# The sample's convolution over past tokens, all eight channel blocks on VectorE as products and sums along the innermost axis

**Trace summary.** How to read it: one execution, slowest core, us unless ns; L and a number is a source line. 1 busy time by engine, 2 the same in 40 slices (tenths; PEclk the granted TensorE clock), 3 DMA queues, 4 the chain that set the end, 5 groups by cost and what they waited for, 6 DMA issues and landing times.

```text
span 858.2 us, 17025 instructions; the slowest of 8 cores (855.9 to 858.2 us)
## 1 busy us (share of the span) xinstructions
PE 827.8 (96%) x5704; PEld 469.3 (55%) x5704; DVE 528.4 (62%) x960; ACT 403.6 (47%) x824; POOL 214.7 (25%) x365
## 2 busy tenths in 40 slices
PE   4899999999999999999999999999999999999995
PEld 1446667777765666664444444466664444444542
DVE  3668954776549534574598682177783864346577
ACT  2485444655768305432357644356675830120344
POOL 2610105655220102110275001155632000010032
PEclk9999999999999999999999999999999999999998
DMA  8977734666585998959535969676677349949013
GB/s 215 173 120 143 107 51 65 102 106 111 96 120 85 168 204 154 213 134 203 81 116 148 169 167 195 164 141 107 127 119 178 64 64 190 244 142 161 35 52 146
DMA packets 52824, 115.44 MB, mean 135 GB/s; under 512 B 26162, under 2 KB 30386, under 8 KB 46851
## 3 DMA queue, kind: packets, MB, share of 16 engines
q0 software_dynamic: 17872, 62.96, 48.3%
q1 hardware_dynamic: 34868, 51.39, 19.3%
HBM read 145.95 MB, written 19.65 MB: 193 GB/s over the span
## 4 chain that ended last, share of the span: by engine, by line
PE 90%; DVE 3%; issue 2%; DMA 2%; ACT 1%; POOL 1%; SPq 0%; DVEq 0%; ACTq 0%; POOLq 0%
PE ps L329 51%; PE ps L352 18%; PE ps L340 7%; PE ps L433 4%; PE pst L379 2%; DMA xa<-x_p 2%; PE ps L729 1%; PE ps L632 1%; PE ps L582 1%; PE ps L602 1%; PE ps L601 1%; PE ps L456 1%; PE ps L361 0%; PE ps L403 0%; PE pst L413 0%
## 5 line engine op out<-in xcount | busy, mean ns | idle before, releaser
L329 PE MATMUL ps<-hA,slab 128*128 128x384 bf16 (+1 forms) x1344 | 211.6, 317 | 2.1 <-ACT zr L930 1.4
L329 PE MATMUL ps<-hB,slab 128*128 128x512 bf16 x896 | 198.4, 379 | 0.0
L329 PEld LDWEIGHTS ps<-hA,slab 128*128 128x128 bf16 x1344 | 130.1, 98 | 76.7 <-issue 3.8
L329 PEld LDWEIGHTS ps<-hB,slab 128*128 128x128 bf16 x896 | 86.4, 98 | 102.1 <-issue 2.5
L1368 POOL DMA_DIRECT2D slab<-wslab x52 | 31.0, 599 | 289.7 <-PE ps L329 158.8
L1446 POOL DMA_DIRECT2D rep<-ur x128 | 67.1, 559 | 89.1 <-DVE ur L1173 45.3
L1171 DVE TENSOR_TENSOR ur<-sg,ps 128x384 bf16<-128x384 bf16 (+2 forms) x40 | 23.2, 581 | 60.6 <-PE ps L329 60.6
L352 PE MATMUL ps<-slab,x1T 128*128 128x512 bf16 x256 | 58.5, 379 | 0.0
L329 PE MATMUL ps<-za,slab 128*128 128x384 bf16 (+2 forms) x320 | 58.3, 342 | 0.0
L352 PE MATMUL ps<-slab,mT 128*128 128x512 bf16 x256 | 57.5, 379 | 0.5 <-DVE mT L1302 0.5
L943 ACT ACTIVATE gT<-ps 128x384 bf16<-128x384 f32 (+2 forms) x40 | 20.8, 522 | 79.2 <-PE ps L329 79.1
(11 more groups left out here) (192 smaller groups left out, 1330.7 us busy)
## 6 DMA issues: line engine op xcount, KB each, us to landing
slab<-wslab POOLq DMA_DIRECT2D x46, 1024.0 KB, 14.1
xt<-x_p SPq DMA_DIRECT2D x16, 512.0 KB, 14.1
S0f<-sgla SPq DMA_DIRECT2D x16, 512.0 KB, 12.9
gss<-S0f SPq DMA_DIRECT2D x16, 512.0 KB, 7.0
y_p<-xt SPq DMA_DIRECT2D x15, 512.0 KB, 2.6
xa<-x_p SPq DMA_DIRECT2D x8, 512.0 KB, 14.5
S0b<-sgla POOLq DMA_DIRECT2D x16, 256.0 KB, 8.2
xb<-x_p SPq DMA_DIRECT2D x8, 512.0 KB, 15.7
```

The costliest lines, as they stand in the source:

```text
L329: ins = pe.matmul(p[:, 0:n], lhsT=sl[:, k * 512 + off:k * 512 + off + 128], rhs=src[:, k, c0:c0 + n], start=(k == 0), stop=(k == 7))
```

**Timings so far.**

| | before |
|---|---|
| time, median of 3 runs | 859.14 us (858.94 to 859.29) |
| profiled execution: time, span of its slowest core | 859.25 us, 858.2 us |
| TensorE busy | 827.8 us (96% of the span), 5704 matmuls |
| VectorE busy | 528.4 us (62%), 960 instructions |
| ScalarE busy | 403.6 us (47%) |
| GpSimd busy | 214.7 us (25%) |
| chain that ended last | PE 90%, DVE 3%, issue 2%, DMA 2%, ACT 1%, POOL 1% |
| granted TensorE clock, mean of each core | 0.995 to 0.998 of full speed |
| 16-column sample matmuls (L435) | 64 on `rep`, 128 on `past` |

**Computes.**

```python
CONV_DIM, CONV_WIDTH = 1024, 31

def causal_dwconv(u, buf, w, b):
    # u: (B, T, C); buf: (B, W-1, C) previous inputs; w: (W, C); b: (C,)
    ext = jnp.concatenate([buf.astype(u.dtype), u], axis=1)
    out = lax.conv_general_dilated(ext, w[:, None, :], window_strides=(1,), padding='VALID',
                                   feature_group_count=u.shape[-1], ...)      # depthwise, over time
    return out + b, ext[:, -(CONV_WIDTH - 1):]

u = glu_a * sigmoid(glu_g)
cv, new_buf = causal_dwconv(u, conv_buf, w_dw, b_dw)
cv = silu(layernorm(cv, g_ln, b_ln))
y_b = (cv * silu(z_b)) @ w_b_out
```

**Modification.** The matmuls on `past` for blocks 4 to 7 and the loads of `past` go away. VectorE works all eight blocks: for two blocks and one new token at a time it multiplies the past rows by the taps in one instruction (`prod`, float32) and sums the products along the innermost axis in another, so 16 products and 16 sums take the place of 120 instructions. The past rows come from a new input with the 30 rows innermost, in two loads. `accs` is added to `cv` for eight blocks instead of four.

```diff
 def conv(hf, c):                       # TensorE
-                if c >= 4:
-                    pe.wait_ge(*e_sb[k].ge(c))
                 ps_s = ps.take(pe, "conv", hf, c, 2)
...
                         ins = pe.matmul(p[:, i * 128:(i + 1) * 128], lhsT=w, rhs=rep[k][:, g, 4 - b:132 - b], start=(b == 0), stop=(b == 4))
-                        if hf == 0 and (b == 0 or c >= 4):
-                            ins = pe.matmul(ps_s[:, g * 16:(g + 1) * 16], lhsT=w, rhs=past[k][:, g, 4 - b, :] if b else rep[k][:, g, 132:148], start=(b == 0), stop=(b == (4 if c >= 4 else 0)))
+                        if hf == 0 and b == 0:
+                            pe.matmul(ps_s[:, g * 16:(g + 1) * 16], lhsT=w, rhs=rep[k][:, g, 132:148], start=True, stop=True)
...
             if hf == 0:                # VectorE, between the query/key stage and the first u
+                def past_sum(i):
+                    c, m = 2 * (i // 4), i % 4
+                    dve.wait_ge(*v_acc.ge("prod", i))
+                    dve.tensor_reduce(out=accs[c // 4][:, c % 4:c % 4 + 2, 16 * m:16 * m + 16], in_=prod[i % 2][:, :, :, 0:30 - m], axis=mybir.AxisListType.X, op=ALU.add).then_inc(*v_acc.up("sum", i))
+
                 dve.wait_ge(*e_tapc.ge())
-                dve.wait_ge(*e_pastc.ge())
-                for k in range(30):
-                    n = min(64, 480 - 16 * k)
-                    for c in range(4):
-                        src, w = pastc[:, c, 16 * k:16 * k + n], tapc[:, c, k:k + 1]
-                        if k == 0:
-                            ins = TSC(out=accs[:, c, :], in0=src, scalar1=w, scalar2=None, op0=ALU.mult)
-                        else:
-                            dve.wait_ge(*v_acc.ge(k - 1, c))
-                            ins = STT(out=accs[:, c, 0:n], in0=src, scalar=w, in1=accs[:, c, 0:n], op0=ALU.mult, op1=ALU.add)
-                        ins.then_inc(*v_acc.up(k, c))
+                for i in range(16):
+                    c, m = 2 * (i // 4), i % 4
+                    if m == 0 and c < 4:
+                        dve.wait_ge(*e_pastc[c // 2].ge())
+                    if i >= 2:
+                        dve.wait_ge(*v_acc.ge("sum", i - 2))
+                    src = pastc[0] if c == 0 else pastc[1][:, c - 2:c]
+                    TT(out=prod[i % 2][:, :, :, 0:30 - m], in0=src[:, :, :, m:30], in1=tapc[:, c:c + 2, 0:30 - m].unsqueeze(2).broadcast_to([128, 2, 16, 30 - m]), op=ALU.mult).then_inc(*v_acc.up("prod", i))
+                    if i:
+                        past_sum(i - 1)
+                past_sum(15)
+                dve.wait_ge(*v_acc.ge("sum", 15))
...
-                if hf == 0 and c < 4:
-                    dve.wait_ge(*v_acc.ge(29, c))
+                if hf == 0:
+                    dve.wait_ge(*v_acc.ge("sum", c // 2 * 4 + 3))
                     t = tokens_s(cv[:, c, :])
-                    TT(out=t, in0=t, in1=accs[:, c, :].rearrange("p (o s) -> p o s", o=4), op=ALU.add).then_inc(*v_add.up(c))
+                    TT(out=t, in0=t, in1=accs[c // 4][:, c % 4, :].rearrange("p (o s) -> p o s", o=4), op=ALU.add).then_inc(*v_acc.up("cv", c))
...
-            def load_sb(c):             # GpSimd's queue, blocks 4 to 7, 256 KB each
-                ...
-                pool.dma_start(out=past[c % 2][:].rearrange("p g m s -> p (g m s)"), in_=sbuf_d[c]).then_inc(*e_sb[c % 2].up(c))
...
         sp.wait_ge(*a_enb.ge(0, 1))    # SyncE's queue
-        sp.dma_start(out=pastc[:], in_=sconv[0:512, :].rearrange("(c p) t -> p c t", p=128)).then_inc(*e_pastc.up())
+        sp.dma_start(out=pastc[0][:].rearrange("p c s k -> p c (s k)"), in_=pastc_d[0:256, :].rearrange("(c p) t -> p c t", p=128)).then_inc(*e_pastc[0].up())
+        sp.wait_ge(*a_enb.ge(0, 3))
+        sp.dma_start(out=pastc[1][:].rearrange("p c s k -> p c (s k)"), in_=pastc_d[256:1024, :].rearrange("(c p) t -> p c t", p=128)).then_inc(*e_pastc[1].up())
```

More of the change, by code:

```diff
@@ L86, in build_program @@
     tap_d = dti("tap", [8, 128, 320])
-    sbuf_d = dti("sbuf", [8, 128, 512])
     wup_d = dti("wup", [17, 512])
     cst_d = dti("cst", [128, 32])
-    tapc_d = dti("tapc", [128, 120])
+    tapc_d = dti("tapc", [128, 240])
+    pastc_d = dti("pastc", [D, 480])
     vec_d = dti("vec", [128, 96])
@@ L206, in build_program @@
     attm = [over(rT0, 26240 + 1024 * i, f"attm{i}", [128, 512], BF16, 28288) for i in range(2)]
-    past = [over(rT0, 28288 + 1024 * i, f"past{i}", [128, 8, 4, 16], BF16, 30336) for i in range(2)]
     tap = [over(rT0, 30336 + 640 * i, f"tap{i}", [128, 20, 2, 8], BF16, 31872) for i in range(2)]
@@ L215, in build_program @@
     CV = [over(rT0, 38528, "cv0", [128, 8, 1152], BF16, 56960), nc.alloc_sbuf_tensor_at("cv1", [128, 8, 1024], BF16, offset=rHA)]
-    tapc = over(rT0, 66464, "tapc", [128, 4, 30], F32, END)
-    pastc = over(rT0, 0, "pastc", [128, 4, 480], F32, 7680)
-    accs = over(rVM, 16384, "accs", [128, 4, 64], F32, 17408)
+    tapc = over(rT0, 66464, "tapc", [128, 8, 30], F32, END)
+    pastc = [over(rT0, 0, "pastc0", [128, 2, 16, 30], F32, 4736), over(rT0, 4736, "pastc1", [128, 6, 16, 30], F32, 17408)]
+    accs = [over(rVM, 16384, "accs0", [128, 4, 64], F32, 17408), over(rT0, 28288, "accs1", [128, 4, 64], F32, 30336)]
+    prod = [over(rT0, 19584, "prod0", [128, 2, 16, 30], F32, 24192), over(rT0, 31872, "prod1", [128, 2, 16, 30], F32, 35968)]
     halo = over(rT0, 65152, "halo", [128, 8, 8, 4], BF16, 66456)
@@ L250, in build_program @@
     e_tap = [dsig(f"d_tap{i}") for i in range(2)]
-    e_sb = [dsig(f"d_sb{i}") for i in range(2)]
     e_cv = [dsig(f"d_cv{i}") for i in range(4)]
@@ L255, in build_program @@
     g_row = sig("mm_row")
-    e_pT, e_css, e_csu, e_gsp, e_tapc, e_pastc = [dsig("d_" + n) for n in ("pT", "css", "csu", "gsp", "tapc", "pastc")]
-    v_acc, v_add = sig("v_acc"), sig("v_add")
+    e_pT, e_css, e_csu, e_gsp, e_tapc = [dsig("d_" + n) for n in ("pT", "css", "csu", "gsp", "tapc")]
+    e_pastc = [dsig(f"d_pastc{i}") for i in range(2)]
+    v_acc = sig("v_acc")
     g_h, g_r, g_V, g_z, g_K, g_Q, g_kdT, g_za = [sig("mm_" + n) for n in ("h", "r", "V", "z", "K", "Q", "kdT", "za")]
@@ L1222, in dve_program @@
                 dve.wait_ge(*e_cv[c % 4].ge(hf, c))
-                if hf == 0 and c < 4:
-                    dve.wait_ge(*v_acc.ge(29, c))
+                if hf == 0:
+                    dve.wait_ge(*v_acc.ge("sum", c // 2 * 4 + 3))
                     t = tokens_s(cv[:, c, :])
-                    TT(out=t, in0=t, in1=accs[:, c, :].rearrange("p (o s) -> p o s", o=4), op=ALU.add).then_inc(*v_add.up(c))
-                    dve.wait_ge(*v_add.ge(c))
+                    TT(out=t, in0=t, in1=accs[c // 4][:, c % 4, :].rearrange("p (o s) -> p o s", o=4), op=ALU.add).then_inc(*v_acc.up("cv", c))
+                    dve.wait_ge(*v_acc.ge("cv", c))
                 for to, of in zip(parts_t(hf, sq[:, c, :]), parts(hf, cv[:, c, :])):
@@ L1421, in load_tap @@
                 pool.dma_start(out=tap[c % 2][:].rearrange("p a b c -> p (a b c)"), in_=tap_d[c]).then_inc(*e_tap[c % 2].up(hf, c))
-            def load_sb(c):
[L1424 to L1427, removed]
-                pool.dma_start(out=past[c % 2][:].rearrange("p g m s -> p (g m s)"), in_=sbuf_d[c]).then_inc(*e_sb[c % 2].up(c))
             def halo_save(c):
@@ L1451, in pool_program @@
                 load_tap(c)
-                if hf == 0:
-                    load_sb(c)
-                else:
+                if hf:
                     halo_back(c)
@@ L1468, in pool_program @@
                     load_tap(j + 2)
-                    if hf == 0:
-                        load_sb(j + 2)
                     move_u(j + 2)
@@ L1728 @@
     tap = np.ascontiguousarray(tap.transpose(3, 6, 0, 5, 1, 4, 2).reshape(8, 128, 320))
-    tapc = np.ascontiguousarray(f(w_dw)[0][0:30, 0:512].reshape(30, 4, 128).transpose(2, 1, 0).reshape(128, 120))
+    tapc = np.ascontiguousarray(f(w_dw)[0][0:30].reshape(30, 8, 128).transpose(2, 1, 0).reshape(128, 240))
     if _NC is None:
@@ L1737 @@
         sl = slice(c * NSEQ_S, (c + 1) * NSEQ_S)
-        past = np.zeros((32, NSEQ_S, D), np.float32)
-        past[2:] = state_conv[0, sl].transpose(1, 0, 2)
-        past = past.reshape(4, 8, NSEQ_S, 8, 8, 16).transpose(3, 5, 1, 4, 0, 2).reshape(8, 128, 512)
         in_maps.append({
@@ L1747 @@
             "sconv": np.ascontiguousarray(state_conv[0, sl].transpose(2, 1, 0).reshape(D, 480)),
-            "sbuf": np.ascontiguousarray(past), "tap": tap, "tapc": tapc,
+            "tap": tap, "tapc": tapc, "pastc": np.ascontiguousarray(state_conv[0, sl].transpose(2, 0, 1).reshape(D, 480)),
             "wslab": wslab, "wpe": wpe, "con": con, "wup": wup, "cst": cst, "vec": vec, "row": np.ascontiguousarray(row),
```

**Predicted.** The prediction took TensorE, busy 96% of the span, to bound the kernel: 859.1 us less 3.2 us for the removed matmuls, plus 0.2 us for new small waits, gives 856.1 us, range 854.9 to 859.3.

**Outcome.** New time over old: 0.9956, so close to no change.

| | before | after |
|---|---|---|
| time, median | 859.04 us (858.41 to 859.29, 4 runs) | 854.84 us (854.43 to 855.64, 4 runs) |
| ratio | | 0.9956, 95% interval 0.9944 to 0.9967 |
| profiled execution: time, span of its slowest core | 859.25 us, 858.2 us | 854.54 us, 853.5 us |
| TensorE busy, matmuls | 827.8 us, 5704 | 825.1 us, 5576 |
| VectorE busy, instructions | 528.4 us, 960 | 540.3 us, 876 |

What follows compares the result with a forecast made beforehand.

Steps and rivals of the forecast that it cites:

- What leaves TensorE: On TensorE in blocks 4 to 7, four fewer matmuls save 0.10 to 0.11 us a group, 3.1 to 3.4 us over 32.
- VectorE's block of 35 to 36 us: VectorE's new products and sums take about 2.2 us a pair, 35 to 36 us in all, ending near 131 instead of 118.
- TensorE needs what follows from the first `u` only at block 0's convolution: First `u` comes about 2 us late, but TensorE needs what follows from it only at block 0's convolution, at 143.6 us.
- the 134 to 136 that were forecast: Slack limit: VectorE's new block may end near 134 to 136 us before TensorE waits.
- The way to the other side: Innermost-axis sums on VectorE at half the products' rate: block 52 us, ending at 147, time about 868 us; chance of slower 0.13.
- The sum, 856.1 us: Whole kernel's forecast time: 859.1 us less 3.2 us, with 0.2 us added.
- new small waits: An allowance of 0.2 us added to the forecast time, with no place in the kernel named.

**Why the prediction was right in the gain, and which step of it named the wrong wait.**

The time fell by 3.8 us (interval 2.8 to 4.8) where 3.0 us were forecast. The main cause is that 128 small matmuls left TensorE, which is busy 97% of the span and has 89% of the chain of waits that ends last: each costs about 25 ns from start to start, and between the first attention matmul and the first matmul of the layer norm's sums TensorE needs 106.9 us instead of 110.0. With these matmuls alone taken out of the kernel before, the same stretch took 106.9 us and the whole kernel 3.4 us less (2.2 to 4.6); with matmuls of the same size put back into the changed kernel the stretch took 110.1 us and the whole kernel 858.19 us, 0.8 us below the kernel before (1.5 below to 0.1 above).

- **What leaves TensorE, 3.1 to 3.4 us.** Right: 3.1 us. It had to be read from the distance between the starts of neighbouring groups of matmuls, without the small ones (0.30 us) and with them (0.41 us). The busy time of 170 ns a matmul would have made it 22 us.
- **VectorE's block of 35 to 36 us, ending near 131.** Right: 35.4 us, ending at 129.7. The sum along the innermost axis, for which the kernel before had no row, runs at the product's rate (1.15 and 1.16 us for 960 elements), and the wait of each product for the sum before it is 0.10 us. VectorE ended up busier by 12 us, and this cost nothing in that stretch: with the matmuls put back it took 110.1 us where the kernel before took 110.0.
- **TensorE needs what follows from the first `u` only at block 0's convolution.** This step named the wrong wait. With the block stretched to 46.0 us (all eight blocks in the old form) TensorE waited 5.55 us, and with every sum done twice (51.5 us) 11.24 us, both times for a PSUM bank (a buffer that TensorE's matmuls write into) in the GLU stage that the first `u` has to empty, some 8 us ahead of the convolution. By these two the block may last about 40.4 us, until 134.7 in the changed kernel's time. That is inside the 134 to 136 that were forecast, but by luck, as the forecast worked it out from the wait at the convolution. The changed kernel keeps 5.0 us of slack.
- **The way to the other side, sums at half rate, 868 us.** It did not happen. With every sum done twice, which makes the block as long as that, the kernel took 14.5 us more than the changed one (13.8 in the mean span of the cores), where 12 us had been put. What was missing is the clock: after TensorE's 11.2 us without work the granted clock was 0.50, and the 16 matmuls behind it took 4.4 us at 1.2 GHz where they take 2.5 at 2.4 GHz.
- **The sum, 856.1 us.** It lies 1.3 us above the median of 854.84 us, which is itself just under the lower end of the range, 854.9; by the ratio the forecast's 859.1 us become 855.3, which is inside it. The 3.1 us are shown. Of the rest, up to about 1 us in the medians, some is scatter: the kernel before had a mean span over its cores of 857.3 us in its profiled execution and of 856.6 in its 15 later ones. A part is not: with the matmuls put back the cores' mean span still lay 0.3 us below the kernel before (0.1 to 0.5), so something other than these matmuls, which the forecast put at nothing, gives some 0.3 us, and what it is stays open. The 0.2 us added for new small waits found no counterpart in the time.

**What to carry to other kernels.**

The price of a small matmul is the distance between the starts of two repeating groups with and without it, and never its busy time. Work may be moved onto an engine with idle time as long as its longer block ends before the first thing behind it that the bounding engine waits for; look for that among the buffers that the block's successor has to empty, and not only among the data that it makes. And where the limit is passed, TensorE loses more than the wait, since its clock falls with it: 5.5 us of wait cost 7.5 us here, and 11.2 us cost 13.1.

Of the form of the work: two instructions for each group of 864 to 960 products did in 35.4 us what one tap at a time did in 46.0 us. Here that is the difference between a gain of 3.8 us and a kernel slower than before (863.24 us, one run).

**What the runs showed of the hardware.**

- A 16-column matmul between 128-column ones adds 25 ns on TensorE (0.10 us for four), at the full clock.
- A float32 `tensor_reduce` over innermost runs of 27 to 30 elements takes as long as a float32 product of the same count: 1.04 to 1.15 us against 1.06 to 1.16 us for 864 to 960 elements.
- A VectorE instruction that waits for the one just before it starts 0.10 us after that one's end (96.38 + 1.15 to 97.63), where one that waits only for an older instruction starts about 0.1 us ahead of it (97.63 + 1.09 to 98.64).
- After 5.5 us without matmuls TensorE's granted clock was 0.50 (1.2 GHz) in the stretch in which it worked off the next 16 matmuls, and 0.94 in the 4 us behind that. This cost 2.0 us; after 11.2 us without matmuls it cost 1.9 us.
